# Projection copies and value blocks moved ahead of norms, weight sums behind them, key turns regrouped, fewer filler matmuls

**Trace summary.** One profiled execution on the slowest core, in us unless ns is written; L12 is line 12 of the kernel. 1 busy time (PEld: TensorE's weight loads), 2 busy tenths in 40 slices (PEclk: granted clock), 3 DMA queues, 4 the chain that ended last, 5 costly groups with the idle time before them and its releaser, 6 DMA issues.

```text
span 915.2 us, 15363 instructions
## 1 busy us (share of the span) xinstructions
PE 883.2 (97%) x5953; PEld 458.1 (50%) x5953; DVE 356.3 (39%) x1021; ACT 328.0 (36%) x908; POOL 111.1 (12%) x89
## 2 busy tenths in 40 slices
PE   9899999999998999999999999999999999999995
PEld 6355454444466556666666555583333333333332
DVE  2622226343266465565564555762111111111130
ACT  1432432333456565555655555111111111111110
POOL 4723200000000000000000000001222222222111
PEclk9999999999999999999999999999999999999998
DMA  9863332221075010110101322997999999999942
GB/s 351 342 225 139 107 146 93 92 74 65 27 293 171 26 69 24 47 70 2 70 24 48 119 90 93 406 373 304 368 387 390 386 393 392 389 395 383 377 130 34
DMA packets 38616, 181.00 MB, mean 198 GB/s; under 512 B 8528, under 2 KB 10480, under 8 KB 23952
## 3 DMA queue, kind: packets, MB, share of 16 engines
q1 hardware_dynamic: 29088, 160.09, 44.2%
q0 software_dynamic: 6912, 17.32, 7.6%
q10 hardware_dynamic: 2544, 2.61, 0.9%
HBM read 155.05 MB, written 32.80 MB: 205 GB/s over the span
## 4 chain that ended last, share of the span: by engine, by line
PE 87%; DVE 5%; DMA 2%; issue 2%; ACT 2%; SPq 0%; DVEq 0%; ACTq 0%
PE ps L2311 18%; PE ps L1835 18%; PE ps L2143 10%; PE ps L2329 9%; PE ps L2079 6%; PE ps L2045 5%; PE ps L2059 5%; PE ps L2294 3%; PE ps L1889 2%; DMA arena<-in_x 2%; PE ps L2243 2%; PE ps L1826 1%; PE ps L2108 1%; PE ps L1965 1%; PE ps L1937 1%
## 5 line engine op out<-in xcount | busy, mean ns | idle before, releaser
L1835 PE MATMUL ps<-arena 128*128 128x512 f32 x440 | 194.9, 597 | 7.3 <-DVE arena L1400 4.0
L2311 PE MATMUL ps<-arena 128*32 128x512 f32 x1536 | 170.4, 594 | 0.8 <-ACT arena L1222 0.8
L1835 PEld LDWEIGHTS ps<-arena 128*128 128x128 f32 x440 | 82.7, 191 | 110.0 <-issue 109.2
L2143 PE MATMUL ps<-arena 128*128 128x512 f32 x224 | 114.6, 595 | 0.3 <-DVE arena L1509 0.3
L2311 PEld LDWEIGHTS ps<-arena 128*32 128x32 f32 x1536 | 47.3, 109 | 105.5 <-issue 104.4
L1101 ACT ACTIVATE arena<-arena 128x256 f32<-128x256 f32 (+6 forms) x144 | 82.8, 576 | 20.7 <-DVE arena L1564 20.3
L2329 PE MATMUL ps<-arena 128*32 128x512 f32 x768 | 87.0, 592 | 0.6 <-ACT arena L1245 0.6
L1474 DVE COPY arena<-ps 128x256 f32<-128x256 f32 (+2 forms) x108 | 46.5, 431 | 95.9 <-PE ps L2059 95.3
L1564 DVE CUSTOM_DVE_ANT_0 arena<-ps,arena 128x256 f32<-128x256 f32 (+6 forms) x144 | 75.0, 540 | 0.9 <-PE ps L2045 0.9
L1784 DVE SCALAR_TENSOR_TENSOR arena<-ps,arena 128x256 f32<-128x256 f32 x24 | 11.6, 484 | 160.3 <-ACT arena L1239 160.3
L796 POOL DMA_INDIRECT arena<-h_rows,arena x24 | 25.0, 1043 | 368.8 <-DVE arena L1733 351.2
(11 more groups left out here) (197 smaller groups left out, 963.8 us busy)
## 6 DMA issues: line engine op xcount, KB each, us to landing
arena<-in_wexp SPq DMA_DIRECT2D x92, 1024.0 KB, 23.0
arena<-in_x SPq DMA_DIRECT2D x18, 512.0 KB, 6.3
arena<-in_w_in SPq DMA_DIRECT2D x7, 1024.0 KB, 9.1
arena<-in_xT SPq DMA_DIRECT2D x9, 512.0 KB, 5.9
x_scaled<-arena SPq DMA_DIRECT2D x4, 1024.0 KB, 7.3
x_sums<-arena SPq DMA_DIRECT2D x4, 1024.0 KB, 8.3
arena<-x_scaled SPq DMA_DIRECT2D x8, 512.0 KB, 4.4
arena<-x_sums SPq DMA_DIRECT2D x4, 1024.0 KB, 4.9
```

What stands on the lines that cost most here:

```text
L1835: ins = mm(bank(b), lhs[:, k], weights_of(ps_, name, k), start=(start and k == 0), stop=(k == 3), skip_group_check=not start)
L2143: ins = mm(bank(6), turned[t % 2][:, c], w_out[:, c, 512 * n:512 * n + 512], start=(c == 0), stop=(c == KD - 1))
L2311: ins = mm(bank(s % 2)[u:u + UNIT], xgt[:, s % 2, k, u:u + UNIT], stored(expert_of(s, q), k * 512), start=(k == 0), stop=(k == KD - 1), ti ...
```

**Timings so far.**

| what | value |
|---|---|
| median of 3 runs | 915.92 us (914.45 to 917.27) |
| the profiled execution's own time; its span | 917.02 us; 915.2 us |
| TensorE matmul busy | 883.2 us (97%) |
| VectorE busy, ScalarE busy | 356.3 us (39%), 328.0 us (36%) |
| chain of work that ended last | TensorE 87%, VectorE 5%, DMA 2%, issue 2%, ScalarE 2% |
| TensorE wait for block22_out's VectorE operation (L1400) | 4.0 us in 6 waits, longest 1.9 us |
| TensorE wait for sixth_out's ScalarE copy (L942) | 3.2 us in 1 wait |
| TensorE wait for a ScalarE square (L889) before a score matmul | 0.9 us in 1 wait |

**Computes.**

```python
h = RMSNorm(x); z = h @ W_in          # columns [qA | kA | vA | qB | kB | vB]
qa, ka: per-head RMSNorm, then rotary on the first 16 of 64 dims
qb, kb: per-head RMSNorm
# mixer A: 8 query heads, 2 key heads, own chunk + 2 previous chunks of 64, learned sinks
# mixer B: 8 heads, own chunk + 8 previous chunks, bias by relative distance
x = x + W_out @ concat(RMSNorm_a(out_A), RMSNorm_b(out_B))
x = x + HierMoE(RMSNorm(x))           # best of 4 groups, then best 2 of 8 gated experts
```

**Modification.** In the first stage ScalarE copies `u2` (`sixth_out`) ahead of the inverse root for the first key norm, and its six loads of constants are issued after `last_block_out`. VectorE does the two scalings of constants (L1414, L1415) in the second stage, and the first pair's mixer A keys are normed behind the value blocks; TensorE turns these keys in the second stage, after `second`. The odd tiles' mixer B keys of stages 0 to 2 are turned one place later, together with the next stage's late turns, ahead of `fourth`. In stage 3 three of the second pass's four weight sums stand behind the value blocks and `keys_a_out`; in stages 4 to 7 `block22_out` stands ahead of the head sums of the query. In the last stage the squares of the last mixer B queries are made after the first attention step, and the scores of mixer B in that step wait for `last_block_out`'s copy in place of the squares. The filler after the first scores has 4 matmuls in place of 12.

```diff
--- before.py
+++ after.py
@@ -81,7 +81,7 @@
 
     p = n % PAIRS
     if n <= PAIRS:
-        return (("kB", 2 * n - 1, 6),) if n else ()
+        return (("kB", 2 * n - 1, 6),) if n == PAIRS else ()
     return (("qA", 2 * p - 2, 5), ("qA", 2 * p - 1, 6))
 
 
@@ -89,7 +89,7 @@
 
     p = n % PAIRS
     if n < PAIRS:
-        return (("kB", 2 * p, 4),) + ((("kB", NT - 1, 7),) if p == PAIRS - 1 else ())
+        return ((("kB", 2 * p - 1, 6),) if p else ()) + (("kB", 2 * p, 4),) + ((("kB", NT - 1, 7),) if p == PAIRS - 1 else ())
     return (("qB", 2 * p, 4),) + ((("qB", 2 * p - 1, 7),) if p else ()) + (
         (("qA", NT - 1, 3), ("qB", NT - 1, 5)) if p == PAIRS - 1 else ())
 
@@ -947,7 +947,8 @@
                 act.wait_ge(s_z, group_count(n, "m4"))
                 dst = z_qb[:, 1] if ps_ else z_k[:, 1, 128:640]
                 nc.scalar.activation(dst, bank((n + 2) % 3), ACT.Copy, scale=rsx[:, t:t + 1]).then_inc(s_outa, 1)
-                squares(odd_heads(n), bank((n + 2) % 3), rsx[:, t:t + 1])
+                if n < STAGES - 1:
+                    squares(odd_heads(n), bank((n + 2) % 3), rsx[:, t:t + 1])
 
             def keys_values_out(p, h):
                 t = 2 * p + h
@@ -1013,13 +1014,15 @@
                     fifth_out(0)
                     even_squares(0)
                     mixer_a_key_squares(0)
-                    heads_rstd(("kB", 0))
                 sixth_out(n)
                 if n == 0:
+                    heads_rstd(("kB", 0))
                     heads_rstd(("kA", 0))
                 if n < PAIRS - 1:
                     for t in range(2 * n + 2, 2 * n + (5 if n == PAIRS - 2 else 4)):
                         square_x(t)
+                turns_out(late_turns(n))
+                last_block_out(n)
                 if n == 0:
                     act.dma_start(sum_a, d["sum4"]).then_inc(s_side, 16)
                     act.dma_start(maska, d["maska"]).then_inc(s_side, 16)
@@ -1027,8 +1030,6 @@
                     act.dma_start(kta[:, ROWS:], d["cka"]).then_inc(s_side, 16)
                     act.dma_start(vb[:, NT:, :], d["cvb"]).then_inc(s_side, 16)
                     act.dma_start(va[:, NT, :], d["cva"]).then_inc(s_side, 16)
-                turns_out(late_turns(n))
-                last_block_out(n)
             for n in range(PAIRS, STAGES):
                 p, items = n - PAIRS, norms(n)
                 heads_rstd(odd_heads(n - 1))
@@ -1174,8 +1175,12 @@
                 probs(w + 1, 2)
                 turned_out(w, 1)
                 probs(w + 1, 3)
-                if w in (0, 3):
-                    heads_rstd(("qA", 7) if w == 0 else ("qB", 7))
+                if w == 0:
+                    heads_rstd(("qA", 7))
+                    act.wait_ge(s_outa, copies(STAGES - 1, "c21"))
+                    squares(("qB", 7))
+                if w == 3:
+                    heads_rstd(("qB", 7))
             heads_out(NW - 1)
 
             def choice_exps(n):
@@ -1411,19 +1416,22 @@
             weight_sum(0, "t3")
             weight_sum(0, "t4")
             dve.wait_ge(s_const, 16 * 6)
-            link(nc.vector.tensor_scalar(gcol[:, 0:2], gcol[:, 0:2], HD ** -0.5, None, ALU.mult))
-            link(nc.vector.tensor_scalar(nsinks, sinks, -1.0, None, ALU.mult))
             for item in norms(0)[0:2]:
                 head_sums(item)
-                head_norms(item)
+            head_norms(norms(0)[0])
             block12_out(0)
             block22_out(0)
-            keys_a_out(0)
+            head_norms(norms(0)[1])
             for n in range(1, PAIRS):
                 items = norms(n)
                 head_sums(odd_heads(n - 1))
                 head_norms(odd_heads(n - 1))
+                if n == 1:
+                    nc.vector.tensor_scalar(gcol[:, 0:2], gcol[:, 0:2], HD ** -0.5, None, ALU.mult)
+                    link(nc.vector.tensor_scalar(nsinks, sinks, -1.0, None, ALU.mult))
                 block11_out(n)
+                if n == 1:
+                    keys_a_out(0)
                 head_sums(items[0])
                 head_norms(items[0])
                 if n == PAIRS - 1:
@@ -1434,14 +1442,12 @@
                     weight_sum(1, "t1")
                 head_sums(("kA", 2 * n))
                 head_norms(("kA", 2 * n))
-                if n == PAIRS - 1:
-                    weight_sum(1, "t3")
-                    weight_sum(1, "t2")
                 block12_out(n)
                 block22_out(n)
+                keys_a_out(n)
                 if n == PAIRS - 1:
-                    weight_sum(1, "t4")
-                keys_a_out(n)
+                    for name in T_ORDER[1][1:]:
+                        weight_sum(1, name)
             for n in range(PAIRS, STAGES):
                 p, items = n - PAIRS, norms(n)
                 if p:
@@ -1456,8 +1462,8 @@
                         head_sums(item)
                         head_norms(item)
                 block12_out(n)
+                block22_out(n)
                 head_sums(("qA", 2 * p))
-                block22_out(n)
                 head_norms(("qA", 2 * p))
                 head_sums(("qA", 2 * p + 1))
 
@@ -1982,6 +1988,8 @@
                 second(n)
                 if p == PAIRS - 1:
                     sample_z_parts(ps_)
+                if n == 1:
+                    turn_keys_a(0)
                 if n == PAIRS:
                     pe.wait_ge(s_tev, PAIRS)
                 if 1 <= n <= PAIRS:
@@ -2006,7 +2014,7 @@
                 if n == STAGES - 1:
                     pe.wait_ge(s_zso, 5)
                 turn_heads(late_turns(n))
-                if ps_ == 0:
+                if 1 <= n < PAIRS:
                     turn_keys_a(p)
                 fourth(n)
             pe.wait_ge(s_tea, TURN_COUNT["qB", NT - 1])
@@ -2022,7 +2030,7 @@
                     pe.wait_ge(s_tea, len(TURNS))
                 for m in (0, 1):
                     if w == 0 and m == 1:
-                        pe.wait_ge(s_sq, len(NORMS))
+                        pe.wait_ge(s_outa, copies(STAGES - 1, "c21"))
                     segs, _, width = keys_of(w, m)
                     runs = []
                     c = 0
@@ -2175,7 +2183,7 @@
                         pe.wait_ge((s_ota, s_h2a)[kind], 2 * t + half + 1)
 
             scores(0)
-            keep_busy(12, 5)
+            keep_busy(4, 5)
             for w in range(NW):
                 routed = tile_at("routed", w)
                 values(w - 1)
```

**Effect.** The edit saved 1.1% of the run time.

The changed kernel takes 906.38 us (median of 4 runs, 905.66 to 907.38), the kernel before, beside it, 915.69 us (914.45 to 917.27). The ratio is 0.9894, with a 95% interval of 0.9874 to 0.9914: 9.3 us faster, inside the forecast range and 0.5 us above the forecast time.

What follows compares the result with a forecast made beforehand. The prediction took TensorE, busy for 97% of the span, to bound the kernel. Its terms, 5.05 + 1.6 + 0.9 + 0.78 + 0.6 + 1.96 - 0.4, gave 10.5 us; less about 0.5 us, it forecast 905.9 us, range 902.5 to 911.5.

Steps and rivals of the forecast that it cites:

- the whole 5.05 us: Stage 0: u2 copy put first ends TensorE's 3.22 us wait and shortens the seventh group by 1.83 us.
- the wait in stage 3: Stage 3, fourth group: weight sums behind the value block remove a 1.85 us wait, less the added turn; 1.6 us saved.
- odd turns that fall into waits: Stages 1 to 3: odd turns, 0.44 us each by estimate, fall into waits already there; 0.9 us saved together.
- the fourth group's wait: Last stage: the wait of 0.78 us goes.
- the wait ahead of the mixer B scores: Last stage: of the 0.93 us before the first mixer B scores, about 0.6 us is saved.
- the filler: Last stage: two thirds of 2.94 us of filler go, 1.96 us saved.
- the moved squares: ScalarE: the squares put behind the first attention step give back some 0.4 us.
- a loss of 0.5 us: To the end: weights are nowhere waited for in the expert part; nearly all the gain stays, less about 0.5 us.
- The way to a slower kernel: First attention steps: less filler drops the clock, some 14 us of matmuls take twice as long, near 919 us; slower 0.04.

**Why the prediction was right, and where its reasons were not.**

The changed kernel is 9.3 us faster (915.69 to 906.38 us, ratio 0.9894, 0.9874 to 0.9914); forecast were 905.9 us and a range of 902.5 to 911.5.

**Main cause.** About half of the gain is made in stage 0, the first of the eight stages of the projection: 5.2 of 9.6 us by the traces. There TensorE no longer stands idle ahead of the matmul group named `seventh`, and that group runs at full clock. The group behind it, `fourth`, the last of the stage, starts 5.20 us earlier (40.29 to 35.09 us), 5.03 us when both traces are counted from the start of the stage's `fifth` group. With stage 0 alone put back on all its engines, `fourth` was late by 5.02, 4.80 and 4.79 us in stages 0, 3 and 7; the kernel then took 910.82 us, 0.9933 of the kernel before (0.9911 to 0.9955). By the medians that gives back 3.6 of 9.3 us, with intervals of some 2 us to either side; the traces are the sharper measure. What went in stage 0 is a wait of 3.22 us for ScalarE's copy of u2, an intermediate block whose copy the seventh group waits for, and some 1.7 us by which that group was longer at half clock (granted clock 0.51, near the level of 1.2 GHz, in place of 1.00 at 2.4). That the clock made the group long is shown: with filler matmuls in the wait, and nothing else changed, it took 3.68 us in place of 5.33 at a clock of 1.00, and `fourth` started 1.65 us earlier. The Trainium skill, "TensorE: Matmul & The Clock Gate", section "What's actually happening", says that a gate sets this clock by how busy the engine has been recently; the trace agrees, with 0.51 after 3.22 us of idle time.

**The step that failed.** The prediction put the whole 5.05 us down to the copy being put first on ScalarE, and left the new orders of VectorE and TensorE out of that term. The copy moved alone, in the kernel before, made it 5.6 us slower (922.72 against 917.2 us, ratio 1.0061, 1.0040 to 1.0082). `fourth` also waits for the turns of the mixer A keys ahead of it on TensorE, and for a value block that VectorE makes behind the norm of these keys. Once the seventh group ends early, GpSimd's sums for the next stage run beside that norm and stretch it, so that TensorE idled 6.94 us and `fourth` began at half clock (0.50) behind that. Conversely, with only the copy put back into the changed kernel, `fourth` was 1.58 us later, of which 0.36 us were there before the stage's groups began. So with the new orders in place the copy's place is worth 1.2 of the 5.0 us. The other 3.8 us come without it, above all from two scalings of constants, 1.97 us, that no longer stand on VectorE ahead of the head sum for which the copy waited, and from the clock that then doesn't fall; the prediction names the scalings but gives their move no part. That its term came out at the right size is luck to that extent: the change has all the parts, and the prediction's reason covered one of them.

**Weight sums behind the value blocks.** Forecast were 1.6 us for the wait in stage 3 and 0.9 us for odd turns that fall into waits; the stretch from stage 0 to stage 3 gave 2.46 us by the chain, 2.62 by the timeline. With the sums alone put back the fourth group of stage 3 started 1.49 us later, so that the first term holds, though its own parts, 1.85 us of wait less 0.44 for the added turn, give only 1.4. Some 1.0 us is left for the turns and keys, and the timeline places it ahead of the sums: in stage 3 the groups from `fifth` on start at 123.78 us in place of 130.02, 6.24 us earlier, of which 5.20 are stage 0's. The move of the turns wasn't tried by itself.

**The last stage and the filler.** Forecast were 0.78 us for the fourth group's wait, 0.6 us for the wait ahead of the mixer B scores and 1.96 us for the filler; measured were 1.00 us up to the fourth group and 2.60 us from there to the second step's scores. The wait ahead of the mixer B scores fell from 0.93 to 0.35 us, which is the 0.6. With the filler alone put back to 12 matmuls the second step's scores were 2.02 us later, 1.79 of them by the filler, and the delay was still there at the last output projection (2.00 us, of which 0.23 us were there ahead of the filler). The steps behind gave back 0.36 us, as much as forecast (0.4); that it was the moved squares that did it wasn't tried.

**From the attention to the end.** At the last output projection the changed kernel was 10.90 us ahead, where the forecast's sum was 10.5. Forecast was a loss of 0.5 us from there on; the profiled runs show 1.3 us, which is less than the 3.1 us by which the eight profiled runs differ over that part (335.6 to 338.7 us), so it can't be put down to the change. The wait for the first gathered expert rows was 0.64 us longer, and a stretch at half clock fell on the first expert group (5.34 us in place of 3.65), while the kernel before had one on a filler ahead of it (3.77 us in place of 2.24). TensorE waited for no expert weights, as forecast.

**The way to a slower kernel.** The prediction feared that with less filler the clock would fall over the first attention steps. It was 1.00 from 255.5 to 290 us in the changed kernel's trace. In another run, the one with stage 0 put back, which has the same filler, it did fall there, to 0.57 from 289.2 to 292.6 us: two rows of its chain took 3.60 us where the changed kernel's took 2.17. But in the run with the copy moved alone, which has the old 12 filler matmuls, it fell in the attention too, to 0.66 from 300 to 304 us. So a fall there cost about 1.4 us and not the 14 us that the prediction named, and no run shows that less filler brings it on.

**What to carry to other kernels.**

Price a moved copy by the whole chain that stands behind the wait it ends, on every engine: the same move of one copy was worth 1.2 us with the orders on VectorE and TensorE changed as well, and cost 5.6 us without them. When TensorE's idle time goes, look also at how long the group behind it took, for in this kernel about a third of the gain of that stage was clock. And compare two traces by when the same point of the program is reached; that gave each stretch's gain to about 0.2 us up to the last output projection, where whole runs of one kernel on one chip lay up to 7 us apart (912.46 to 919.42 us).

**What the runs showed of the hardware.**

**GpSimd holds up small VectorE operations.** An operation on 32 columns with two inputs in SBUF takes 0.18 to 0.19 us with GpSimd idle (the kernel before, 35.6 to 36.5 us). Beside a GpSimd operation with two inputs it took 1.25 to 1.93 us, ending when that one ended, in three of six cases in the run with the copy moved alone and in three of six in the changed kernel; most of the others took 0.18 us, some of them begun within 0.02 us of a GpSimd operation's start. The changed kernel's timeline, GpSimd and VectorE:

```profile
39.50 1.89 POOL L781 TENSOR_TENSOR arena<-arena 128x1024 f32<-128x1024 f32 x1
39.51 1.93 DVE L1343 TENSOR_TENSOR arena<-arena 128x32 f32<-128x32 f32 x1
```

In the changed kernel this costs nothing, since the norm is off the path there; in the run with the copy alone it made most of the wait of 6.94 us. A value block with one input in PSUM (L1395, L1405) keeps its 0.74 us beside GpSimd. The Trainium skill, "SBUF — State Buffer", section "SBUF: two separate sides", says that GpSimd shares a pair of ports with VectorE operations that have two inputs in SBUF, and that the operation that starts first holds it until it ends while the other is blocked; these rows agree, 39.51 + 1.93 = 41.44 us against 39.50 + 1.89 = 41.39.

**The clock can fall without a long idle time, at places that change from run to run.** Windows of the kernel before:

```profile
596.00:604.20 8.20, 7.59 (x71) 6.85 (x69) 5.87 (x22) 0.81 (x2) 0.00 (x0) 0.99 1.01 399
604.20:608.00 3.80, 3.80 (x28) 3.79 (x29) 2.56 (x15) 1.49 (x2) 0.00 (x0) 0.58 1.01 424
```

In a row of windows the numbers behind the length are TensorE's busy time, its weight loads', VectorE's, ScalarE's and GpSimd's, each with its instructions, then the granted clock, the DMA's busy share and its GB/s. TensorE was busy for 7.59 of the 8.20 us ahead of that fall (0.58), with small matmuls and filler, and its longest stop there was 0.31 us. In the changed kernel the fall came at 608.5 us (0.53), behind a stretch in which it was busy for 1.43 of 3.10 us; of the other six runs one had it at 610 us, two in the attention, at 289 and 301 us, and three had none between the projection and the first expert groups. Each such stretch cost 1.4 to 1.7 us, which is as much as a term of the sum.
